# Linear attention in two directions: order of the state chain, the selection from the scores and the second direction's scores

## What was changed

On VectorE the state chain of a direction now waits for the state products (`summed`) and not for the scores; the selection stands between the chain's context part and its sequence part. On TensorE the scores of the second direction are computed directly behind its state products, ahead of `carried(0)`, and `score` has a wait of its own for ScalarE's copy, which reads `t_ps`. No instruction's work is changed.

```diff
             for d in range(2):
                 att, states, dec = att2[:, d], states2[:, d], dec2[:, d]
-                dve.wait_ge(scored, d + 1)
-                dve.copy_predicated(att.rearrange("p a b t i -> p (a b t) i"),
-                                    flow.upto[:, d].bitcast(U32).unsqueeze(1).to_broadcast([P, 8, P]),
-                                    t_ps[:].rearrange("p a (b i) -> p (a b) i", i=P)).then_inc(selected, 1)
-
                 chain(dve.memset(carry, 0.0))
+                dve.wait_ge(summed, d + 1)
                 order = list(range(NBC)) if d == 0 else list(range(NBC))[::-1]
                 for s in (1, 0):
                     for i, n in enumerate(order):
                         if s == 0 and i == 0:
+                            dve.wait_ge(scored, d + 1)
+                            dve.copy_predicated(att.rearrange("p a b t i -> p (a b t) i"),
+                                                flow.upto[:, d].bitcast(U32).unsqueeze(1).to_broadcast([P, 8, P]),
+                                                t_ps[:].rearrange("p a (b i) -> p (a b) i", i=P)).then_inc(selected, 1)
                             chain(dve.tensor_copy(states[:, n], carry))
...
             def score(d):
+                pe.wait_ge(copied, d + 1)
                 for par in range(2):
...
             turn(1)
             own(0)
             add(1)
+            score(1)
             carried(0)
-            score(1)
             own(1)
             carried(1)
```

## What the kernel has to compute

```python
def gla_chunked(q, k, v, log_a, s0):          # chunks of 64 tokens, 4 heads
    g = jnp.cumsum(chunks(log_a), axis=2)
    g_last = g[:, :, -1:]
    q_t = qc_ * jnp.exp(g)
    k_t = kc_ * jnp.exp(-g)
    k_end = kc_ * jnp.exp(g_last - g)
    att = jnp.where(lower, jnp.einsum('bnihd,bnjhd->bnhij', q_t, k_t), 0.0)
    o = jnp.einsum('bnhij,bnjhv->bnihv', att, vc_)
    d_state = jnp.einsum('bnjhd,bnjhv->bnhdv', k_end, vc_)
    decay = jnp.exp(g_last[:, :, 0])

    def step(S, inp):
        dec, ds = inp
        return dec[..., None] * S + ds, S

    s_final, s_prev = lax.scan(step, s0, (jnp.moveaxis(decay, 1, 0), jnp.moveaxis(d_state, 1, 0)))
    o = o + jnp.einsum('bnihd,bnhdv->bnihv', q_t, s_prev)
    return o, s_final

def bidir_gla(q, k, v, la_f, la_b, qc, kc, vc, lac_f, lac_b):
    oc_f, sc_f = gla_chunked(qc, kc, vc, lac_f, zeros)
    oc_b, sc_b = gla_chunked(flip(qc), flip(kc), flip(vc), flip(lac_b), zeros)
    o_f, _ = gla_chunked(q, k, v, la_f, sc_f)
    o_b, _ = gla_chunked(flip(q), flip(k), flip(v), flip(la_b), sc_b)
    return o_f + flip(o_b), oc_f + flip(oc_b)
```

## The kernel as it stood

| what | value |
|---|---|
| median of 3 runs | 3171.92 us |
| lowest, highest run | 3170.55, 3202.59 us |
| profiled execution: its own time, its span | 3176.01 us, 3174.3 us |
| mean granted clock of TensorE | 0.971 |
| TensorE matmul, weight load | 3100.0 us (98%), 3028.0 us (95%) |
| VectorE, ScalarE, GpSimd | 2159.2 us (68%), 1578.3 us (50%), 282.5 us (9%) |

### One profiled run, no edit

One profiled execution on the slowest core, in us unless ns is written; L12 is line 12 of the kernel. 1 busy time (PEld: TensorE's weight loads), 2 busy tenths in 40 slices (PEclk: granted clock), 3 DMA queues, 4 the chain that ended last, 5 costly groups with the idle time before them and its releaser, 6 DMA issues. The chain is left out here.

```text
span 3174.3 us, 66347 instructions
## 1 busy us (share of the span) xinstructions
PE 3100.0 (98%) x25784; PEld 3028.0 (95%) x25784; DVE 2159.2 (68%) x3611; ACT 1578.3 (50%) x2733; POOL 282.5 (9%) x194
## 2 busy tenths in 40 slices
PE   9899999999999899999999999999999799999998
PEld 9699999999998799999999999999986799999898
DVE  4669888889996659888878886333255455555654
ACT  5264566655554654566655554222154244444443
POOL 0116300000001016300000000000010010000100
PEclk9899999999999999999999999999998799999999
DMA  5256644478896256644489994333350145566364
GB/s 184 70 160 193 195 143 145 156 260 291 286 364 206 85 160 196 196 144 141 152 273 316 314 315 165 98 97 95 99 140 27 49 145 186 167 192 189 132 192 146
DMA packets 172779, 560.64 MB, mean 177 GB/s; under 512 B 22480, under 2 KB 31440, under 8 KB 172000
## 3 DMA queue, kind: packets, MB, share of 16 engines
q1 hardware_dynamic: 172640, 558.82, 54.2%
HBM read 557.71 MB, written 1.05 MB: 176 GB/s over the span
## 5 line engine op out<-in xcount | busy, mean ns | idle before, releaser
L236 ACT ACTIVATE peer_e_hi<-raw 128x1024 fp32r<-128x1024 f32 x560 | 590.6, 1055 | 376.6 <-PE peer_e_out L1501 307.9
L240 DVE TENSOR_TENSOR peer_e_lo<-raw,peer_e_hi 128x1024 fp32r<-128x1024 f32 x498 | 610.7, 1226 | 177.0 <-ACT peer_e_hi L236 172.5
L240 DVE TENSOR_TENSOR ffn_lo<-raw,ffn_hi 128x1024 fp32r<-128x1024 f32 x256 | 312.7, 1224 | 464.7 <-ACT ffn_hi L236 464.7
L236 ACT ACTIVATE ffn_hi<-raw 128x1024 fp32r<-128x1024 f32 x264 | 279.1, 1061 | 527.0 <-PE ffn_acc L2890 333.1
L1497 PE MATMUL peer_e_out<-x_normed,peer_e_hi 128*128 128x256 f32 x2048 | 493.7, 283 | 0.0
L1498 PE MATMUL peer_e_out<-x_normed,peer_e_hi 128*128 128x256 f32 x2048 | 482.2, 278 | 0.0
L1563 PE MATMUL peer_e_out<-peer_h_pair,peer_e_hi 128*128 128x256 f32 x2048 | 477.7, 276 | 0.4 <-DVE peer_e_lo L240 0.4
L1564 PE MATMUL peer_e_out<-peer_h_pair,peer_e_hi 128*128 128x256 f32 x2048 | 477.6, 276 | 0.0
L1497 PEld LDWEIGHTS peer_e_out<-x_normed,peer_e_hi 128*128 128x128 f32 x2048 | 385.6, 188 | 0.0
L1498 PEld LDWEIGHTS peer_e_out<-x_normed,peer_e_hi 128*128 128x128 f32 x2048 | 385.6, 188 | 0.0
L1563 PEld LDWEIGHTS peer_e_out<-peer_h_pair,peer_e_hi 128*128 128x128 f32 x2048 | 384.5, 188 | 0.7 <-issue 0.7
(11 more groups left out here) (637 smaller groups left out, 6019.9 us busy)
## 6 DMA issues: line engine op xcount, KB each, us to landing
raw<-in_l_down SPq DMA_DIRECT2D x256, 512.0 KB, 3.6
raw<-in_l_up SPq DMA_DIRECT2D x256, 512.0 KB, 4.8
raw<-in_ffn_wi SPq DMA_DIRECT2D x176, 512.0 KB, 4.5
peer_e_ring<-in_w_mod SPq DMA_DIRECT2D x144, 512.0 KB, 5.2
raw<-in_ffn_wo SPq DMA_DIRECT2D x88, 512.0 KB, 4.2
raw<-in_l_peer_w_query SPq DMA_DIRECT2D x32, 512.0 KB, 3.6
raw<-in_w_in SPq DMA_DIRECT2D x26, 512.0 KB, 3.7
l_in_raw<-in_l_w_in SPq DMA_DIRECT2D x24, 512.0 KB, 4.3
```

Source lines behind the costliest of these rows:

```text
L236: return act.activation(hi, v, ACT.Copy)
L240: return eng.tensor_tensor(lo, v, hi.bitcast(F32), ALU.subtract)
```

## On the chip

New time over old: 0.9966, so close to no change.

| | before | after |
|---|---|---|
| median of 20 runs | 3170.84 us | 3165.16 us |
| lowest, highest | 3166.79, 3202.59 us | 3151.76, 3184.11 us |
| ratio, 95% interval | | 0.9966 (0.9951 to 0.9981) |
| profiled execution, its span | 3176.01, 3174.3 us | 3171.40, 3169.7 us |
| mean granted clock of TensorE | 0.971 | 0.974 |

The ratio is 0.34% less time, 10.8 us of 3170.84, with 6.0 to 15.5 us inside the interval. It is not the ratio of the two medians, which are 5.7 us apart; the two means are 9.0 us apart. The changed kernel's runs lie in groups (six up to 3157.5 us, six from 3160.7 to 3166.6 us, seven from 3170.4 to 3173.8 us, one at 3184.1 us), so its median hangs on the group in which the middle run falls. In the traces the changed stage itself is 13.9 us shorter.

What follows compares the result with a forecast made beforehand. The stage was taken as a relay between TensorE and VectorE, bound by its own waits: 1.33 us plus 2.72 us won make 4.05 us (0.13%), with the clock's fall about where it was, giving 3168.0 us, between 3160 and 3173.5 us.

Steps and rivals of the forecast that it cites:

- the clock: TensorE's clock in the stage, called the uncertain part: expected to fall to 0.5 about where it did before the change.
- three waits: TensorE's waits before the second state products, last `own` and last `carried`: 2.34, 1.38 and 1.34 us, together 5.06 us.
- the selection would end 0.93 us later: First direction on VectorE: selection ends near 2489.05 us, moving the transposes and `own(0)` behind it by as much.
- 1.33 of the first 2.34 us: Before the second state products: `add(1)` starts near 2492.05 us in place of 2493.38 us, 1.33 us won.
- full clock through the whole stage: The clock holds for the whole linear attention stage: about 15 us more won, chance 7%.
- its way to a slower time: Longer idle before `turn(1)` drops the clock ahead of `own(0)`: about 3 us lost, later clock return, time near 3175 us.

## Afterwards

### Why the prediction was right on the whole and wrong on the clock

**The main cause.** The change made the kernel 0.34% faster (ratio 0.9966, 0.9951 to 0.9981), and the changed stage of linear attention is 13.9 us shorter in the traces, 51.3 to 37.5 us. About 4.0 us of this are waits that went away, and about 9.6 us come from TensorE's clock: with the new order it returns to full within the stage, where the old order left it at half. The prediction said 3168.0 us, between 3160 and 3173.5 us; the median of 20 runs is 3165.16 us. That these lie close is in part luck: the 9.6 us of the clock, more than the whole gain that was forecast, stood nowhere in the sum, and the profiled execution lost 9.2 us of the stage's gain in stages that the change does not touch.

**The waits came out as summed.** The prediction counted on the end of three waits, 5.06 us ahead of the second state products, the last product of the selected scores and the last product with the states. Since the selection would end 0.93 us later, it took 1.33 of the first 2.34 us as won, and came to 4.05 us. In the traces these waits are gone and the one before the second transposes grew from 1.38 to 2.40 us: 4.04 us net. VectorE's selection and chain take 1.29 and 2.53 us in either order.

**The step that failed is the clock.** The prediction said that the clock would fall about where it had, that its course would add nothing, and gave 7% to full clock through the whole stage. What happened was neither. The clock fell about 3 us earlier in the stage, as the first direction's product of the selected scores (`own(0)`) began, and was back 3 us later. This product lost 1.53 us by it. All that followed, up to the end of the last product with the states, ran at full clock: the second state products took 3.39 us in place of 6.04, the last product with the states 3.39 in place of 6.29. The prediction had the first half of this, a fall ahead of `own(0)`, as its way to a slower time, and stopped there: it did not ask what would run right behind the fall.

**What runs behind the fall decides.** In the changed order it is `own(0)`, whose products fill all 128 rows; in the old one it was the second state products, which fill 64 rows and columns, and 7 us of gapless products behind them, with the states and for the scores, which fill 64 rows as well, did not bring the clock back. When the changed kernel was run with `own(0)` behind the second state products, these ran at half clock to their end (6.31 us), the clock returned with `own(0)` behind them, and the stage took 41.6 us. The return moved with `own(0)` in this one trace. A second trace of each kernel gave 51.0 us in the old order and 37.5 us in the new one, and the mean granted clock was 0.9745 over the 20 runs of the changed kernel and 0.9714 over 25 runs of the old one, so it was not the luck of one execution. Where the clock falls can still differ between executions, as one trace of TensorE's part alone shows (below). The Trainium skill, in "TensorE: Matmul & The Clock Gate", section "What's actually happening", says that the slow clock is the default and that activity releases it. The changed kernel's traces agree, with the clock back at 1.00 behind `own(0)`; in the old order the granted clock was 0.50 over 7 us in which TensorE was busy for all 7.

**Filling the waits did not hold the clock.** With identity products added to the old order in the waits before the second transposes and the second state products, the clock fell all the same, 6.7 us later in the stage, amid gapless products with the states, and the stage still took 47.9 us; the kernel's ratio was 0.9999 (0.9977 to 1.0021). So a wait is not needed for the fall; whether the waits brought it on earlier in the old order is not shown, though without them it came later. The Trainium skill, in "TensorE: Matmul & The Clock Gate", section "HAM oscillation — how this bites in real kernels", puts the fall down to idle stretches of TensorE; here the measurement differs, and decides: the clock was 0.50 in a stretch of 3 us with TensorE busy throughout, and TensorE had been busy without a gap since the first state products, 18 us before the fall.

**What each part does.** VectorE's part alone (chain first, selection in its middle) gave a stage of 41.5 us and a ratio of 0.9979 (0.9960 to 0.9999): it is the part that puts `own(0)` on the far side of the fall. TensorE's part alone (the second scores ahead of the first products with the states) gave a ratio of 1.0001 (0.9979 to 1.0023) and a stage of 44.3 us. Its one trace had the clock fall already in the first state products, ahead of any changed instruction; the mean granted clock of its 10 runs, 0.9736, lies between the old order's 0.9714 and the changed kernel's 0.9745. So what this part does to the clock stays open.

**Why whole times show less than the stage.** The profiled executions differ by 4.6 us, not 13.9: in unchanged feed-forward stages TensorE starts either 223 or 214 products in 25 us at full clock, from one execution to the next, and each such stage behind the changed one costs about 7 us more at the lower pace. The changed kernel's profiled execution had two of them, that of before one. Its second trace had none and took 3156.82 us. How often each pace came in the 20 runs behind the medians is not known.

What stays open: why a feed-forward stage has the one pace or the other, and why the last product of the selected scores did not bring the clock back in the old order. There it has a wait of about 1.4 us on either side; in VectorE's part alone it had `carried(1)` directly behind it, and the clock did return. That the gap behind it is the reason was not tried. Nor was it tried whether it is the full height of the products of `own` that counts: they also differ from the others in columns and number.

### What to carry to other kernels

In a stage whose TensorE clock falls, look at what runs right behind the fall. Here the clock came back behind full-height products that ran there without a gap, the narrower ones that followed ran at full clock, and that was worth more than the waits that the new order removed (9.6 us beside 4.0 us). Judge a change of some microseconds in a kernel of milliseconds by the stage in two traces of each side, since unchanged stages moved the whole time by 7 us and more.

### What the runs showed of the hardware that was not expected

In the changed kernel's second trace the clock stayed at 1.00 over 10 us of gapless products behind `own(0)`, of which all but about 2 us, the second `own`, fill 64 rows. In the old order 7 us of such products without a gap left it at 0.50, and in the run with filled waits it fell 5.6 us into them, without a gap. Identical feed-forward code ran at one of two paces, 223 or 214 to 215 products in 25 us, both at a granted clock of 1.00 with TensorE busy throughout, and a stage showed the same pace in every full window of it.
